# Expert tokens as rows in DRAM, and expert units of 1024 FFN columns with 4 KB weight rows

## The edit

An expert now has 4 units: three of 1024 FFN columns and one of 512. Tiles of w1 and w3 hold two blocks of 128 rows by 1024 columns (4 KB rows); the last unit's keep 4 blocks by 512. Tiles of w2 now come in groups of four, and the order is w1, w3, w1, w3, w2, w1, w3, w2, w1, w3, w2. Silu, the product with w3, and both halves of the split of the hidden values run on 1024 columns at a time. The number of tiles (42) and of weight matmuls (504) of an expert stays.

During the dense feed-forward part of layer 0, GpSimd clears `rows_dram` (8 x 256 rows of 4 KB). After the routing, VectorE computes each token's two row numbers, and GpSimd writes the rows of `xn` there by indirect DMA, twice. Experts 1 to 7 load their 128 rows (512 KB) while the expert before runs; TensorE transposes them (8 transposes). Experts 0 to 6 copy their result to `y_sb` and store it as rows (512 KB); during the last expert the rows are gathered by indirect DMA (two times 256 rows) and added to `x` with their gates. Expert 0 still gathers by matmul, and expert 7 still scatters by matmul.

```diff
+WIDE = 2 * UNIT
+EXPERT_UNITS = 4
+UP_W1 = (0, 8, 20, 32)
+UP_W3 = (4, 12, 24, 34)
+DOWN = (16, 28, 36, 40)
...
 # SyncE
             def expert_tiles(it, e):
-                ffn_tiles(MOE, EXPERT_STEPS * it, of("moe_w1"), of("moe_w3"), of("moe_w2"))
+                def up(j, w, f):
+                    if f < EXPERT_UNITS - 1:
+                        for q in range(4):
+                            load(sp, MOE + j + q, step, w[:, 2 * q:2 * q + 2, WIDE * f:WIDE * f + WIDE])
+                    else:
+                        for q in range(2):
+                            load(sp, MOE + j + q, step, w[:, 4 * q:4 * q + 4, WIDE * f:FFN])
+                def down(j, c, tiles):
+                    for q in range(tiles):
+                        load(sp, MOE + j + q, step, w2[:, c + 2 * q:c + 2 * q + 2, :])
...
 # GpSimd
+            def clear_slots():
+                pool.wait_ge(x_updated, 4)
+                nc.gpsimd.memset(y_sb, 0.0).then_inc(zeros_set, 1)
+                ...
+                    pool.dma_start(rows, zeros).then_inc(zeros_out, 16)
...
+            for k in range(2):
+                for b in range(TB):
+                    at = bass.IndirectOffsetOnAxis(ap=row_i[:, k, b:b + 1], axis=0)
+                    pool.indirect_dma_start(out=rows_dram, out_offset=at, in_=xn[:, b, :], in_offset=None).then_inc(xn_scattered, 16)
+            pool.wait_ge(xn_scattered, 64)
+            load_slots(1)
+            for it in range(1, EXPERTS):
+                if it < EXPERTS - 1:
+                    load_slots(it + 1)
+                store_y(it - 1)
+            ...
+            gather_y(0, 0, 0)
+            gather_y(1, 1, 2)
...
 # VectorE, in the tiles of an expert
+                    for j in range(LEAD, FFN_TILES):
+                        split_lo(dve, MOE + j, step)
+                        if j == 10:
+                            hidden(0)
+                        if j == 12 and first and p == 0:
+                            place_rows()
+                        if j == 14:
+                            hidden_lo(0)
+                        if j == 18:
+                            hidden(1)
+                        ...
...
 # TensorE
-            def scatter(it):
+            def transpose_slots(it):
+                pe.wait_ge(xg_in, 16 * it)
+                for c in range(DC):
+                    last = nc.tensor.transpose(ps[:, GATHER_BANKS[c // 4], (c % 4) * P:(c % 4 + 1) * P], xg[:, c * P:(c + 1) * P], ident)
...
+                    up(UP_W1[0], 0, 0, silu_done)
+                    up(UP_W3[0], 0, 2, hid_done)
+                    up(UP_W1[1], 1, 0, silu_done)
+                    transpose_hidden(0)
+                    up(UP_W3[1], 1, 2, hid_done)
+                    down(DOWN[0], 0, 4, first=True)
+                    ...
+                    if not last:
+                        transpose_slots(it + 1)
```

More of the change, by code:

```diff
@@ L67 @@
 PASS_SLOTS = P
+EXPERT_ROWS = 2 * PASS_SLOTS
 ROWS = 16
@@ L228, in build @@
         ga_lo = sem("ga_lo")
+        zeros_set = sem("zeros_set")
+        zeros_out = sem("zeros_out")
+        rows_ready = sem("rows_ready")
+        xn_scattered = sem("xn_scattered")
+        xg_in = sem("xg_in")
+        y_copied = sem("y_copied")
+        y_stored = sem("y_stored")
+        yg_in = sem("yg_in")
         st_done = sem("st_done")
@@ L405, in _, with slots @@
         def _(pool):
+            def slots(e, p):
+                first = EXPERT_ROWS * e + PASS_SLOTS * p
+                return rows_dram[first:first + PASS_SLOTS, :]
             def load_gain(k):
@@ L449, in rotate_queries @@
                     pool.wait_ge(q_roped, 2 * (TB * layer + b + 1))
+            def clear_slots():
+                pool.wait_ge(x_updated, 4)
+                nc.gpsimd.memset(y_sb, 0.0).then_inc(zeros_set, 1)
+                pool.wait_ge(zeros_set, 1)
+                zeros = bass.AP(y_sb.tensor, y_sb.offset, [y_sb.ap[0], [0, EXPERT_ROWS // P], [1, D]])
+                for e in range(EXPERTS):
+                    rows = rows_dram[EXPERT_ROWS * e:EXPERT_ROWS * (e + 1), :].rearrange("(p j) d -> p j d", p=P)
+                    pool.dma_start(rows, zeros).then_inc(zeros_out, 16)
             load_gain(0)
@@ L471, in _, with load_slots, store_y, gather_y @@
             load_gain(4)
+            def load_slots(it):
+                p, e = divmod(it, EXPERTS)
+                if it > 1:
+                    pool.wait_ge(ga_done, 2 * it)
+                pool.dma_start(xg, slots(e, p)).then_inc(xg_in, 16)
+            def store_y(it):
+                p, e = divmod(it, EXPERTS)
+                pool.wait_ge(y_copied, 2 * (it + 1 - p))
+                pool.dma_start(slots(e, p), y_sb).then_inc(y_stored, 16)
+            def gather_y(k, n, free):
+                if free:
+                    pool.wait_ge(x_acc, free)
+                for b in range(TB):
+                    at = bass.IndirectOffsetOnAxis(ap=row_i[:, k, b:b + 1], axis=0)
+                    pool.indirect_dma_start(out=xn[:, b, :], out_offset=None, in_=rows_dram, in_offset=at).then_inc(yg_in, 16)
+            pool.wait_ge(rows_ready, 1)
+            pool.wait_ge(xn_ready, TB)
+            pool.wait_ge(zeros_out, 16 * EXPERTS)
+            for k in range(2):
+                for b in range(TB):
+                    at = bass.IndirectOffsetOnAxis(ap=row_i[:, k, b:b + 1], axis=0)
+                    pool.indirect_dma_start(out=rows_dram, out_offset=at, in_=xn[:, b, :], in_offset=None).then_inc(xn_scattered, 16)
[5 more added lines that the diff above has]
+                store_y(it - 1)
+            pool.wait_ge(y_stored, 16 * (EXPERTS - 1))
+            pool.wait_ge(ga_done, 2)
+            gather_y(0, 0, 0)
+            gather_y(1, 1, 2)
+            pool.wait_ge(routed, 1)
+            more = pool.value_load(full_i[0:1, 0:1], min_val=0, max_val=1)
+            with pool.If(more == 1):
+                for it in range(EXPERTS, 2 * EXPERTS):
+                    load_slots(it)
+                    if it > EXPERTS:
+                        store_y(it - 1)
+                store_y(2 * EXPERTS - 1)
+                pool.wait_ge(y_stored, 16 * (2 * EXPERTS - 1))
+                gather_y(0, 2, 8)
+                gather_y(1, 3, 10)
         @block.scalar
@@ L535, in kv_copy @@
                 def kv_copy(g):
+                    if g == 0 and layer == 1:
+                        act.wait_ge(zeros_out, 16 * EXPERTS)
                     for b in range(TB):
@@ L657, in gathered_hi, with expert_of, expert, silu_of @@
                     act.wait_ge(ga_done, 2 * it + g + 1)
-                    nc.scalar.activation(xT_hi[:, 4 * g:4 * g + 4, 0:P], bank(1 + 2 * g).rearrange("p (k s) -> p k s", s=P),
+                    nc.scalar.activation(xT_hi[:, 4 * g:4 * g + 4, 0:P], bank(GATHER_BANKS[g]).rearrange("p (k s) -> p k s", s=P),
                                          ACT.Copy).then_inc(ga_hi, 1)
[L661 to L668, removed]
+            def expert_of(p):
+                def expert(act, it, first, last):
+                    step = EXPERT_STEPS * it
+                    u0 = DENSE_UNITS + EXPERT_UNITS * it
+                    def silu_of(f):
+                        w = unit_width(f)
+                        multiplied(act, last_w1(f), step)
+                        act.wait_ge(hid_done, u0 + f)
+                        nc.scalar.activation(silu_wide[:, 0:w], banks(0, w), ACT.Silu).then_inc(silu_done, 1)
+                    def hidden_hi(f):
+                        w = unit_width(f)
+                        act.wait_ge(ht_done, u0 + f + 1)
+                        nc.scalar.activation(uT_hi_flat[:, 0:w], banks(6, w), ACT.Copy).then_inc(ht_hi, 1)
+                    def y_copy():
+                        if not (first and p == 0):
+                            act.wait_ge(y_stored, 16 * (it - p))
+                        multiplied(act, MOE + FFN_TILES - 1, step)
+                        for g in range(2):
+                            nc.scalar.activation(y_sb[:, 512 * g:512 * g + 512], bank(4 + g), ACT.Copy).then_inc(y_copied, 1)
+                    for j in range(LEAD, FFN_TILES):
+                        round_hi(act, MOE + j, step)
+                        if j == 6:
+                            silu_of(0)
+                        if j == 14:
+                            hidden_hi(0)
+                        if j == 15:
+                            silu_of(1)
+                        if j == 26:
+                            hidden_hi(1)
+                        if j == 27:
+                            silu_of(2)
+                        if j == 36:
+                            hidden_hi(2)
+                            silu_of(3)
+                        if j == 40:
+                            hidden_hi(3)
@@ L669, in gather_next @@
                     if not last:
                         gathered_hi(it + 1)
```

(109 more changed lines are left out.)

359 lines of the change are left out of this document (218 added, 141 removed).

## The computation

```python
def swiglu(x, w1, w3, w2):
    return (jax.nn.silu(x @ w1) * (x @ w3)) @ w2      # w1, w3: 1024 x 3584, w2: 3584 x 1024

def moe_swiglu(x, w_router, w1, w3, w2):
    logits = (xt @ w_router).astype(jnp.float32)
    top_vals, top_idx = lax.top_k(logits, TOP_K)      # 2 of 8
    gates = jax.nn.softmax(top_vals, axis=-1)
    ...
    ys = lax.map(run, (xs, block_expert)).reshape(n_rows, D)   # swiglu of each expert's tokens
    ys = ys * row_gate[:, None].astype(ys.dtype)
    return jnp.zeros_like(xt).at[row_token].add(ys).reshape(B, S, D)
```

## The kernel as it stood

| | value |
|---|---|
| median of 3 runs | 1546.63 us |
| the profiled execution's own time | 1534.71 us |
| its span in the trace | 1532.9 us |
| TensorE (PE) busy | 1491.2 us, 97% of the span |
| VectorE (DVE) busy | 1166.8 us, 76% |
| ScalarE (ACT) busy | 994.6 us, 65% |
| share of PE in the chain that ended last | 92% |
| DMA traffic | 436.24 MB, mean 285 GB/s |
| mean granted TensorE clock | 0.991 of full speed |

### One profiled run, no edit

How to read it: one execution, slowest core, us unless ns; L and a number is a source line. 1 busy time by engine, 2 the same in 40 slices (tenths; PEclk the granted TensorE clock), 3 DMA queues, 4 the chain that set the end, 5 groups by cost and what they waited for, 6 DMA issues and landing times.

```text
span 1532.9 us, 20368 instructions
## 1 busy us (share of the span) xinstructions
PE 1491.2 (97%) x7022; PEld 1227.9 (80%) x7022; DVE 1166.8 (76%) x965; ACT 994.6 (65%) x939; POOL 34.9 (2%) x61
## 2 busy tenths in 40 slices
PE   6999999999999899999999999999999999999996
PEld 5867788887877788888888888888888888888884
DVE  4576444444657588898988888889889898888885
ACT  4675433444566577777767767777777776776774
POOL 2011000000010000000000000000000000000000
PEclk9999999999999799999999999999999999999998
DMA  9724655555540399989989999999999998999991
GB/s 282 277 71 146 213 187 190 192 192 165 173 164 16 136 342 373 371 317 376 374 312 375 379 322 351 382 338 347 382 354 331 377 374 312 377 369 324 364 380 79
DMA packets 187273, 436.24 MB, mean 285 GB/s; under 512 B 7105, under 2 KB 10849, under 8 KB 187233
## 3 DMA queue, kind: packets, MB, share of 16 engines
q1 hardware_dynamic: 185344, 429.91, 78.1%
q0 software_dynamic: 1888, 5.82, 1.6%
HBM read 434.26 MB, written 1.44 MB: 284 GB/s over the span
## 4 chain that ended last, share of the span: by engine, by line
PE 92%; DVE 4%; issue 2%; ACT 1%; DMA 1%; DVEq 0%; SPq 0%; ACTq 0%
PE ps L289 28%; PE ps L291 27%; PE ps L290 27%; DVE w_lo L280 2%; PE ps L1369 2%; PE ps L1298 2%; DVE x L1020 1%; PE ps L1220 1%; PE ps L1231 1%; PE ps L1208 1%; DMA raw<-in_w_in 1%; PE ps L1207 1%; PE ps L1221 0%; DVE uT_lo L906 0%; PE ps L1197 0%
## 5 line engine op out<-in xcount | busy, mean ns | idle before, releaser
L280 DVE TENSOR_TENSOR w_lo<-raw,w_hi 128x2048 fp32r<-128x2048 f32 x410 | 932.2, 2279 | 275.5 <-ACT w_hi L273 274.4
L273 ACT ACTIVATE w_hi<-raw 128x2048 fp32r<-128x2048 f32 x410 | 782.5, 1909 | 429.0 <-PE ps L291 414.4
L289 PE MATMUL ps<-w_hi,xT_hi 128*128 128x512 f32 (+1 forms) x1344 | 527.8, 393 | 6.8 <-DVE w_lo L280 6.8
L291 PE MATMUL ps<-w_hi,xT_lo 128*128 128x512 f32 (+1 forms) x1344 | 520.9, 388 | 0.0
L290 PE MATMUL ps<-w_lo,xT_hi 128*128 128x512 f32 (+1 forms) x1344 | 520.4, 387 | 0.0
L289 PEld LDWEIGHTS ps<-w_hi,xT_hi 128*128 128x128 f32 x1344 | 253.0, 188 | 59.8 <-issue 5.4
L291 PEld LDWEIGHTS ps<-w_hi,xT_lo 128*128 128x128 f32 x1344 | 252.8, 188 | 52.6
L290 PEld LDWEIGHTS ps<-w_lo,xT_hi 128*128 128x128 f32 x1344 | 253.2, 188 | 49.2
L289 PE MATMUL ps<-w_hi,uT_hi 128*128 128x512 f32 (+1 forms) x600 | 233.7, 389 | 3.6 <-DVE uT_lo L906 3.0
L291 PE MATMUL ps<-w_hi,uT_lo 128*128 128x512 f32 (+1 forms) x600 | 232.5, 387 | 0.0
L290 PE MATMUL ps<-w_lo,uT_hi 128*128 128x512 f32 (+1 forms) x600 | 232.2, 387 | 0.0
(11 more groups left out here) (157 smaller groups left out, 642.9 us busy)
## 6 DMA issues: line engine op xcount, KB each, us to landing
raw<-in_moe_w SPq DMA_DIRECT2D x336, 1024.0 KB, 5.6
raw<-in_dense_w SPq DMA_DIRECT2D x42, 1024.0 KB, 5.0
raw<-in_w_in SPq DMA_DIRECT2D x16, 1024.0 KB, 8.1
raw<-in_w_out SPq DMA_DIRECT2D x8, 1024.0 KB, 6.0
raw<-in_w_uq SPq DMA_DIRECT2D x4, 576.0 KB, 6.5
bias<-ext_dram POOLq DMA_DIRECT2D x16, 128.0 KB, 7.8
raw<-in_w_ukv SPq DMA_DIRECT2D x2, 1024.0 KB, 7.3
raw<-in_w_in SPq DMA_DIRECT2D x2, 640.0 KB, 11.2
```

Source lines behind the costliest of these rows:

```text
L273: nc.scalar.activation(w_hi[:, n % HI, 0:w], raw[:, n % RAW, 0:w], ACT.Copy).then_inc(hi_ready, 1)
L280: nc.vector.tensor_tensor(w_lo[:, n % LO, 0:w], raw[:, n % RAW, 0:w], w_hi[:, n % HI, 0:w].bitcast(F32), ALU.subtract).then_inc(lo_ready, 1)
L289: nc.tensor.matmul(out_ap, x_hi, y_hi, start=start, stop=False)
L291: return nc.tensor.matmul(out_ap, x_lo, y_hi, start=False, stop=stop)
```

## Expected

The prediction took TensorE to bound the expert stage, with DMA close behind. Seven boundaries at 4.7 us gave 33 us, less some 5 us, so 1546.6 - 28, or 1518 us, range 1496 to 1540.

## Measured

The kernel now needs 2.5% less time.

Measured side by side, the kernel after takes 1503.47 us (median of 4 runs, 1500.79 to 1508.1) and the kernel before 1543.39 us (median of 4). The ratio is 0.975, with a 95% interval of 0.9702 to 0.9798: some 39 us, 2.5%, faster.

What follows compares the result with a forecast made beforehand.

Steps and rivals of the forecast that it cites:

- TensorE bounds the expert stage: Expert stage: ScalarE waited 175.4 us of 700 us for TensorE to release a weight buffer, TensorE 1.6 us for weights.
- The sum of single durations: An expert's TensorE work after the change: 504 x 0.227 + 28 x 0.11 + 0.9 = 118.4 us.
- 7 x 4.7 = 33 us: Seven expert boundaries: 2.6 us from the gather, 1.82 us scatter, about 0.3 us for pick's transposes, all on the path.
- I take off some 5 us: Deduction from the 33 us: row numbers on VectorE within the first expert, and waits at the longer 1024-column operations.
- Whether the 33 us arrive hangs on DMA: Expert stage: if DMA stays at 375 GB/s, an expert takes 120.2 us and about 14 us of gain are lost.
- a gap between 375 and 381 GB/s: Expert stage: 118.4 us an expert needs 381 GB/s, mixed rows moved 375; 4 KB rows expected to close it.
- The way to the slower side: GpSimd's row traffic delays weight tiles, TensorE waits 5 us or more each expert: about 1555 us; slower by over 1%: 0.08.

## Looking back

### Why the prediction was right on the whole, and where a step of it failed

The forecast was 1518 us, 28 us faster, within 1496 to 1540; the time is 1503.47 us, 39 us faster by the ratio of 0.975.

The main cause of the measured outcome is that TensorE, which bounds the expert stage, has less work at the boundaries of experts. The one-hot gather of 3.49 us became 8 transposes (forecast at 0.88 us, 0.80 in the trace, 887.47 to 888.27), and seven scatters of 1.82 us and the transposes for them went. With that work put back as work without use in the changed kernel (8 transposes done four times, 8 matmuls more) the period of an expert, the time from one expert's boundary to the next one's, rose from 118.35 to 122.8 us, of the 123.9 us before, and the ratio from 0.975 to 0.9945. So 4.4 of the 5.6 us an expert are lost again with this work alone. That they were gained needed the rest of the change too, as told below.

- "TensorE bounds the expert stage" was right. ScalarE waited 175 us in 700 for TensorE before and 177 after.
- The period was forecast at 118.4 us and measured at 118.35. The sum of single durations (504 matmuls at 0.227 us, 28 transposes, 0.9 us) holds, as from 650 to 1350 us no wait of TensorE is left. The same sum gives 123.1 us for the kernel before; the prediction didn't make it, nor compare it with the period of 123.9 us in the trace.
- "7 x 4.7 = 33 us" was too small. The term it put at nothing is TensorE's waits for `w_lo`, the lower half of a weight tile that VectorE computes: it counted 1.6 us in 700 and not those of the weight loads. From 650 to 1350 us of the kernel before TensorE waited 2.0 us and its weight loads 4.5 us, a little after each boundary, which fits the 0.8 us by which the period stood above the sum of durations. These waits went too, so seven boundaries gave 39 us.
- "I take off some 5 us", for the computation of row numbers and for waits at the longer operations, was too much. The row numbers took VectorE 3.8 us in expert 0, and TensorE waited behind them once, for 1.44 us. From 650 to 1350 us TensorE was busy for 700.00 us in the kernel after and waited for nothing, and the whole expert stage, from the first weight matmul to the last scatter, gave 39.0 us (988.0 to 949.0).
- "Whether the 33 us arrive hangs on DMA", and that rows of 4 KB would close a gap between 375 and 381 GB/s, was wrong: there was no gap to close. With w1 and w3 tiles of 2 KB rows in the changed kernel the time was 1501.71 us, the period 118.33 us, and the same 382 GB/s flowed. With the experts' rows cut to 64 bytes the period was 118.35 us as well. The 375 GB/s at a share of 1.02 had been what TensorE asked for, and no limit. That longer rows move somewhat faster does show in one stretch of 20 us of expert 0: 411 GB/s with 4 KB rows, and 391 with 2 KB rows while ScalarE waited 5.7 us for tiles. Both are above what a period needs, so it was worth nothing.
- The way to the slower side, tiles delayed by the row traffic, didn't come. A tile took 7.3 us from issue to landing instead of 5.6, and neither ScalarE, VectorE nor TensorE waited for one in the expert stage.

What the prediction left out altogether is that less work on TensorE isn't less time by itself. In the kernel before, with 4.2 us of this work left out at each boundary (8 transposes for the gather, one matmul for the scatter) and nothing else changed, the period fell by only 1.5 us (123.9 to 122.4, ratio 0.9923). Two things had hidden behind the gather and the scatter. One is what TensorE needs from ScalarE and VectorE around the transposes of the hidden values: VectorE's product before the first ones of an expert (0.74 us of wait), and the copy and subtraction behind the last ones (1.00 us). The other is VectorE's burst of four additions and two splits of the last expert's result, which delays `w_lo`. With a weight tile put between at both places the period stayed at 122.4 us: the first wait went, the second stayed (5.6 us over six boundaries, of 6.0), and those for `w_lo` grew from 5.9 to 10.4 us. Cutting the burst alone, on top of the lighter TensorE work, brought 1.3 us (121.1), burst and order together 2.0 us (120.4, ratio 0.9798). The changed kernel has neither: the results of experts 0 to 6 leave through ScalarE and GpSimd's DMA and are added once during the last expert, and two or more weight tiles lie between transposes and their users. With the burst put back into the changed kernel, as work without use, the period rose by 1.55 us and the ratio to 0.9839, and TensorE waited for `w_lo` again. The forecast counted on neither. That its period came out right, with all of TensorE's cut arriving as time, is to that extent luck: it gave no reason why no wait would be left, and the change happened to avoid both.

Open is how much the wide units do apart from the order that they bring; the unchanged units of 512 columns, with the lighter TensorE work, the other order and the burst cut, reached 120.4 us against 118.35, with 0.95 us of wait before the last unit's w2 matmuls and some for `w_lo`, and a version without these wasn't tried. The computation of row numbers in expert 0 wasn't tried by itself; that it caused the wait of 1.44 us is read from the trace.

### What to carry to other kernels

Where one engine bounds a loop, sum its instructions over one period and compare with the period in the trace: the difference is what waits cost, and the sum is what is left once they go. Before work is taken off that engine, ask which chain of other engines runs in its shade, and give that chain other cover, or the saved time comes back as a new wait (here 2.7 of 4.2 us). DMA engines that are busy all the time beside an engine that bounds the loop may simply be fed as fast as buffers come free, as here at 355 to 382 GB/s; before calling them the limit, look for an engine that waits for a landing.

### What the runs showed of the hardware

- The busy share of the DMA engines isn't a measure of their capacity. From 650 to 1350 us they had a share of 0.97 at 355 GB/s (before), 1.00 at 382 (after), 1.03 at 382 (after with 2 KB rows) and 0.99 at 372 (after with nearly no rows), while neither ScalarE, VectorE nor TensorE waited for DMA. "Perfetto Trace Analysis" of the Trainium skill warns in section "Identifying the Most-Contended Engine" that occupancy misleads for the 16 DMA engines; these four runs agree.
- Row length at a full share: from 590 to 610 us weight tiles with 4 KB rows came at 411 GB/s (share 1.03) and nobody waited for one; with w1 and w3 in 2 KB rows it was 391 GB/s (1.04), and ScalarE waited for six tiles, up to 1.4 us each. These are two single traces.
- DMA moved 382 GB/s for one core over 700 us, weight loads and rows together, and 372 with nearly no rows. The Trainium skill, "DMA: Bandwidth & Descriptors", section "Where 436 GB/s comes from", gives about 358 GB/s as the limit that binds transfers between HBM and SBUF, and names a measurement of 425 GB/s. The runs go past the first figure and stay below the second.
- Granted clock of TensorE: in the stretch from 460 to 480 us, within the attention of layer 1, it was 0.66 of full speed in the profiled run of after, a mean between its two levels of 1.2 and 2.4 GHz, and 1.00 in that of before. In the 20 us ahead of the fall TensorE had been busy for 19.36 us at a clock of 1.00. The changed kernel with nearly no row traffic has the same work up to the expert stage, and its clock was 1.00 in that stretch; the transposes of expert 1's rows began there at 638.2 us, and in the profiled run of after at 650.8: 12.6 us between two runs of the same work.
